# Splitting the operand of the two head sums of a time-mixing (RWKV) layer into a rounded and a low part

### What is the reference?

```python
kk = (k * k_k).astype(jnp.float32)
kk = kk / jnp.maximum(jnp.linalg.norm(kk, axis=-1, keepdims=True), 1e-12)
k = k * (1 + (a - 1) * k_a)
...
y = _wkv7_scan(r, decay, k, v, -kk, kk * a.astype(jnp.float32))
...
bonus = (jnp.sum(r * k * r_k, axis=-1, keepdims=True) * v).reshape(B, L, D_INNER)
```

### What was edited?

Three tiles in fp32r are added: `sum_hi`, `sum_lo` (128x272) and `ones_r` (128x128, a copy of the ones made once by ACT). ACT copies the operand of each head sum to `sum_hi`, DVE subtracts to make `sum_lo`, and PE makes two fp32r products in place of one fp32 product. PE waits for `rw_sum_lo`. The square is now linked, because the copy reads it. The bonus copy is in level 6 on ACT, the subtraction of the bonus behind `feats_last` in level 6 on DVE, that of the squares in level 1 ahead of the wait for the second product. For pair 0 both stand ahead of the loop. One semaphore is shared anew (`mix_hi_ready` for `yo_hi_ready`) with a matching count.

```diff
+        sum_hi = ctx.enter_context(nc.sbuf_tensor("sum_hi", [P, T2], F32R))
+        sum_lo = ctx.enter_context(nc.sbuf_tensor("sum_lo", [P, T2], F32R))
+        ones_r = ctx.enter_context(nc.sbuf_tensor("ones_r", [P, P], F32R))
...
                         if j == R_KK:
-                            pe.wait_ge(S("rw_kk2"), q + 1)
+                            pe.wait_ge(S("rw_sum_lo"), 2 * q + 1)
                         if j == R_BONUS:
-                            if q == 0:
-                                pe.wait_ge(S("rw_feats"), 1)
-                            else:
-                                pe.wait_ge(S("rw_step"), 7 * q - 1)
+                            pe.wait_ge(S("rw_sum_lo"), 2 * q + 2)
...
                     elif j in (R_KK, R_BONUS):
-                        ins = nc.tensor.matmul(b[:, 0:T2], C("ones64"), kk2 if j == R_KK else tk, start=True, stop=True)
+                        low = sum_lo[:, :]
+                        nc.tensor.matmul(b[:, 0:T2], ones_r[:, :], sum_hi[:, :], start=True, stop=False)
+                        ins = nc.tensor.matmul(b[:, 0:T2], ones_r[:, :], low, start=False, stop=True)
...
             def square_key(q):
                 act.wait_ge(S("proj_taken"), taken_n[0])
-                nc.scalar.activation(kk2, gin[:, q % 2, 2, :], ACT.Square, scale=V("rwkv_k_k_2", q)).then_inc(S("rw_kk2"), 1)
+                link(nc.scalar.activation(kk2, gin[:, q % 2, 2, :], ACT.Square, scale=V("rwkv_k_k_2", q)))
+                nc.scalar.activation(sum_hi[:, :], kk2, ACT.Copy).then_inc(S("rw_sum_hi"), 1)
+
+            def round_bonus(q):
+                if q == 0:
+                    act.wait_ge(S("rw_feats"), 1)
+                else:
+                    act.wait_ge(S("rw_step"), 7 * q - 1)
+                nc.scalar.activation(sum_hi[:, :], tk, ACT.Copy).then_inc(S("rw_sum_hi"), 1)
...
+            nc.scalar.activation(ones_r[:, :], C("ones64"), ACT.Copy)
             exponentials(0)
...
             split_rw(1, R_R)
+            round_bonus(0)
             for p in range(PAIRS):
...
                     keep_even(p, l)
+                    if l == LEVELS - 1 and p + 1 < PAIRS:
+                        round_bonus(p + 1)
...
+            def lower_sum(q, full, i):
+                dve.wait_ge(S("rw_sum_hi"), 2 * q + i + 1)
+                V_.tensor_tensor(sum_lo[:, :], full, sum_hi[:, :].bitcast(F32), ALU.subtract).then_inc(S("rw_sum_lo"), 1)
...
             for part in (feats_key, feats_decayed_key, feats_bonus):
                 part(0)
+            lower_sum(0, kk2, 0)
             feats_norm(0, 0)
             feats_norm(0, 1)
             feats_unit(0)
             feats_last(0)
+            lower_sum(0, tk, 1)
             lower_rw(1, R_K)
...
                         feats_unit(p + 1)
                         feats_last(p + 1)
+                        lower_sum(p + 1, tk, 1)
+                    elif ahead and l == 1:
+                        lower_sum(p + 1, kk2, 0)
                     dve.wait_ge(S("rw_delta"), 6 * p + l)
```

More of the change, by code:

```diff
@@ L2044, in round_yo @@
                 act.wait_ge(S("rw_pair_done"), b)
-                nc.scalar.activation(yo_hi[:, a:b, :], yo[:, a:b, :], ACT.Copy).then_inc(S("yo_hi_ready"), 1)
+                nc.scalar.activation(yo_hi[:, a:b, :], yo[:, a:b, :], ACT.Copy).then_inc(S("mix_hi_ready"), 1)
             act.wait_ge(S("half_bias_ready"), 1)
@@ L2815, in lower_yo @@
             def lower_yo(a, b, n):
-                dve.wait_ge(S("yo_hi_ready"), n)
+                dve.wait_ge(S("mix_hi_ready"), 4 + DT + n)
                 V_.tensor_tensor(yo_lo[:, a:b, :], yo[:, a:b, :], yo_hi[:, a:b, :].bitcast(F32), ALU.subtract).then_inc(S("yo_lo_ready"), 1)
```

### Where does the old version spend its time?

One profiled execution on the slowest core, in us unless ns is written; L12 is line 12 of the kernel. 1 busy time (PEld: TensorE's weight loads), 2 busy tenths in 40 slices (PEclk: granted clock), 3 DMA queues, 4 the chain that ended last, 5 costly groups with the idle time before them and its releaser, 6 DMA issues.

```text
span 1496.5 us, 27754 instructions
## 1 busy us (share of the span) xinstructions
PE 1441.4 (96%) x10892; PEld 1314.7 (88%) x10892; DVE 1024.6 (68%) x1960; ACT 906.0 (61%) x2120; POOL 59.0 (4%) x30
## 2 busy tenths in 40 slices
PE   7999988899999999898999999999999999999998
PEld 7898978888999999797888898989999888799986
DVE  4468674646778875787778777777777546567764
ACT  4467655656557775466666666666666545556653
POOL 1343100000000000000000000000000000000000
PEclk9999999999999999999999999999999999999999
DMA  8464532222545554332111101111111036333340
GB/s 347 172 203 141 195 125 101 85 85 85 170 156 183 198 169 166 144 116 85 54 58 58 57 30 57 58 58 48 39 57 57 29 124 229 130 117 121 114 134 35
DMA packets 27215, 171.68 MB, mean 115 GB/s; under 512 B 3760, under 2 KB 6224, under 8 KB 7248
## 3 DMA queue, kind: packets, MB, share of 16 engines
q1 hardware_dynamic: 25904, 168.81, 32.5%
q10 hardware_dynamic: 1184, 1.11, 0.2%
HBM read 168.84 MB, written 1.08 MB: 114 GB/s over the span
## 4 chain that ended last, share of the span: by engine, by line
PE 79%; DVE 11%; ACT 7%; issue 2%; DMA 0%; DVEq 0%; SPq 0%; ACTq 0%
PE bank L781 10%; PE bank L782 9%; PE bank L783 9%; PE bank L1144 3%; PE bank L1311 3%; PE bank L1327 3%; PE bank L765 2%; PE bank L1145 2%; PE bank L1146 2%; PE bank L1164 2%; PE bank L953 2%; DVE ring L2853 2%; PE bank L1304 1%; DVE ring_lo L683 1%; PE bank L1240 1%
## 5 line engine op out<-in xcount | busy, mean ns | idle before, releaser
L683 DVE TENSOR_TENSOR ring_lo<-ring,w_hi 128x1024 fp32r<-128x1024 f32 x122 | 150.1, 1235 | 92.0 <-ACT w_hi L1583 91.2
L683 DVE TENSOR_TENSOR ring_lo<-ring,w_hi_rw 128x1024 fp32r<-128x1024 f32 x126 | 153.5, 1221 | 48.2 <-ACT w_hi_rw L1583 47.0
L1583 ACT ACTIVATE w_hi<-ring 128x1024 fp32r<-128x1024 f32 x144 | 151.7, 1056 | 27.5 <-PE bank L783 14.3
L1583 ACT ACTIVATE w_hi_rw<-ring 128x1024 fp32r<-128x1024 f32 x126 | 132.5, 1054 | 38.1 <-PE bank L1500 15.7
L1551 ACT ACTIVATE arena<-bank 128x272 f32<-128x272 f32 (+3 forms) x173 | 70.2, 406 | 115.1 <-PE bank L783 49.6
L1144 PE MATMUL bank<-x_hi,w_hi_rw 128*128 128x272 f32 x384 | 130.6, 340 | 0.9
L1146 PE MATMUL bank<-x_hi,ring_lo 128*128 128x272 f32 x384 | 110.8, 289 | 0.0
L1145 PE MATMUL bank<-x_lo,w_hi_rw 128*128 128x272 f32 x384 | 110.7, 288 | 0.0
L781 PE MATMUL bank<-u_hi,w_hi 128*128 128x256 f32 x320 | 90.7, 283 | 1.5 <-DVE ring_lo L683 1.5
L782 PE MATMUL bank<-u_lo,w_hi 128*128 128x256 f32 x320 | 90.5, 283 | 0.0
L783 PE MATMUL bank<-u_hi,ring_lo 128*128 128x256 f32 x320 | 88.9, 278 | 0.0
(11 more groups left out here) (517 smaller groups left out, 4546.8 us busy)
## 6 DMA issues: line engine op xcount, KB each, us to landing
ring<-wstream SPq DMA_DIRECT2D x151, 1024.0 KB, 4.9
arena<-spread_norms SPq DMA_DIRECT2D x1, 2048.0 KB, 6.9
con<-consts SPq DMA_DIRECT2D x1, 2024.0 KB, 13.7
h<-xT SPq DMA_DIRECT2D x1, 1024.0 KB, 6.1
sq<-spread SPq DMA_DIRECT2D x1, 1024.0 KB, 6.1
arena<-spread SPq DMA_DIRECT2D x1, 1024.0 KB, 4.6
arena<-wlora ACTq DMA_DIRECT2D x1, 1024.0 KB, 9.5
out<-arena SPq DMA_DIRECT2D x4, 256.0 KB, 2.1
```

Of the source, the lines that this page charges most:

```text
L683: ops.tensor_tensor(lo, whole, hi.bitcast(F32), ALU.subtract).then_inc(S(signal), 1)
L1583: nc.scalar.activation(hi, whole, ACT.Copy).then_inc(S("w_hi_ready"), 1)
```

### How long did it take before?

| | |
|---|---|
| median of 3 runs | 1498.13 us (1496.17 to 1499.54) |
| the profiled execution's own time | 1498.26 us |
| its span | 1496.5 us |
| busy share: PE, weight loads, DVE, ACT | 96%, 88%, 68%, 61% |
| granted TensorE clock, mean over the span | 0.989 of full speed |
| the 16 RWKV pairs | about 676 us to 1180 us of the span |

### What happened to the run time?

The edit cost 1.0% of the run time.

The changed kernel took 1512.21 us (median of 4 runs, 1511.96 to 1513.54), the kernel before 1498.13 in the same series (3 runs, 1496.17 to 1499.54): ratio 1.010, 95% interval 1.0085 to 1.0114. It is slower by 14.1 us; the forecast was 13.5 more than before, 1511.5. All medians here are of fast runs: one slow run of the kernel before (1594.58 us) and one of e6 (6926.36 us) are left out.

The account below looks back on a forecast made before the run. DVE and ACT, not PE alone, were taken to hold the chain through a pair: 4.9 (DVE) + 6.7 (ACT) + 0.35 + 0.75 + 0.8 - 0 (PE) = +13.5 us on 1498.13, stated as 1511.5; range 1504 to 1516.5.

Parts of the forecast that it names:

- PE's share is not the bound of the pair: PE is busy 96% of the span, but about 12 of a pair's 31.5 us on the chain are not PE's.
- both covers: PE's 0.175 us per sum becomes wait: for ACT's L2095 at the key sum, at L1207 for the bonus.
- DVE's term: Bonus subtraction between L2813 and L2899 on the chain: 0.352 us in each of pairs 2 to 15, 4.9 us.
- ACT's term: Linked square and rounding copy between L2074 and L2088: 0.455 us in pairs 0 to 14, taken as 6.7 us.
- The first pairs: One-time costs: +0.8 us ahead of the loop, +0.35 in level 1 of pair 0, +0.75 in pair 1.
- the row of handovers: Ahead of pair 0, after L2813: ACT's copy (0.42), DVE's subtraction (0.43), two more signals (0.1) before PE starts, +0.95 us.
- PE as the bound: Rival: PE bounds all of the pair, additions are hidden and 0.175 us per sum gained, about 1492.6 us; 8%.
- one of the two additions is hidden: Rival: an unseen buffer or slot hides DVE's 4.9 or ACT's 6.7 us, giving 1505 to 1506.5 us; 10%.
- The lower clock: Rival: longer PE holes of about 0.9 us in each pair bring the clock down, over 1517 us; 4%.
- the things that the profile was to show: Signs: pair 32.3 us from 31.5, L1207's wait total 3.6 to about 15 us, PE's busy total falling.
- PE's gain is exactly nothing: PE's saving of 0.175 us for each of 32 sums, 5.6 us in all, taken as 0 at both sums.

Follow-up runs that it names:

- e6: Changed kernel with the copy of the squares later on ACT (as e3) and the bonus subtraction of pairs 1 to 15 on GpSimd; 1505.66 us.
- e4: Changed kernel with all its additions and waits, but each head sum made by one fp32 product as before; 1511.96 us.
- e1: Changed kernel with only the sum of key squares split, the bonus one fp32 product as before; 1506.66 us.
- e2: Changed kernel with only the bonus sum split, the key squares one fp32 product and the square not linked; 1506.15 us.
- e11: As e10, but the two sums of pair 0 left as single fp32 products; 1496.51 us.
- e12: Kernel before, nothing split, with two moves: bonus operand made in level 4 ahead of the wait, square in level 1; 1495.59 us.
- e9: As e3, with the bonus operand made in level 4 ahead of a wait and its subtraction on DVE where the operand was made before; 1499.00 us.
- e3: Changed kernel with the square not linked, its rounding copy moved on ACT to level 1 and its subtraction on DVE to level 2; 1505.36 us.
- e10: As e9, with the square itself moved to level 1, its copy to level 2, its subtraction to level 3; 1498.11 us.
- e5: Changed kernel with the bonus subtraction for pairs 1 to 15 moved from DVE to GpSimd; 1513.44 us.

### Why was the prediction right?

**PE's share is not the bound of the pair.** Right, and shown by e4, in which PE's savings were taken back at next to no cost (0.33 us in 14 rounds, nothing in the median round), by e1 and e2, in which each half alone loses, and by e11 against e12. The saving itself, forecast at 0.175 us a sum, is 0.2 where PE does not wait (e11), and both covers that the prediction named hold: the wait for ACT in level 4 for the key sum, DVE's run for the bonus.

**DVE's term.** Forecast 0.352 us a pair, 4.9 in all; e2 gives 0.345 (0.35 in one round). It is the place that counts: e9 does the subtraction in level 4, and the term is gone.

**ACT's term.** Forecast 0.455 a pair, 6.7 in all; e1 gives 0.48 (0.47 in one round), and e3 removes it. In the changed kernel the link shows as the square's full 0.53 us ahead of the copy at 925.71.

**The first pairs.** For these the forecast was 0.8 + 0.35 + 0.75 us besides the squares of two pairs at 0.8, 2.7 in all up to the turn of pair 1. The square of pair 0 starts at 680.43 before and 679.63 after; from it to the third turn of pair 1 it is 50.23 and 53.18: +2.95. Of this, 1.63 lie between the turns of pairs 0 and 1 (30.66 and 32.29 us), and PE's rows give them term by term, counted from the turn of pair 0. The transpose of level 2 starts at 4.22 before and 4.56 after: the 0.35 of level 1. The gram products of pair 1 start at 22.00 and 23.15: 0.8 more, where 0.75 was forecast. The turn is another 0.48 later: the square. The remaining 1.32 lie ahead of the turn of pair 0 (forecast 0.8 and a square). Ahead of pair 0, ACT and then DVE of the changed kernel:

```profile
688.41 0.43 ACT L1962 ACTIVATE sum_hi<-con 128x272 fp32r<-128x272 f32 x1 [3.69 <-DVE arena L2833]
...
688.87 0.44 DVE L2814 TENSOR_TENSOR sum_lo<-con,sum_hi 128x272 fp32r<-128x272 f32 x1 [0.49 <-ACT sum_hi L1962]
```

ACT waits for the last feature, DVE for ACT, and PE starts at 689.36: the row of handovers that was forecast at 0.95 us. e11, which leaves this part out, is 1.6 us under e10 in the medians, beside a forecast of 0.8 with bounds 0.4 and 1.6. The traces are sharper: from the square of pair 0 to the turn of pair 1 it is 51.92 us in e10 and 50.96 in e11, 0.96.

**The sum.** The pieces of the profiled spans (1496.5 and 1510.2, +13.7) are: -0.80 up to the square of pair 0, +2.95 to the turn of pair 1, +10.36 in the 14 rounds, +1.19 from the turn of pair 15 to the end. The forecast put 2.7 and 10.8 in the two middle ones and nothing outside. The pairs thus made +13.3, and the outer pieces, which nearly cancel, are of the size by which unedited stretches differ between executions. That the total came out within 1 us of the forecast is partly luck; that one round is 0.81 us longer, where 0.352 + 0.455 was forecast, is not.

**The rivals.** PE as the bound fell with e4 and e11. That one of the two additions is hidden fell with e1 and e2: both come out in full. The lower clock is no part of the result: the mean granted clock over the 14 rounds is 1.00 before and after.

**What was off.** Two of the things that the profile was to show did not come so. PE's busy total hardly fell (1441.4 to 1441.1): the durations of its products overlap and two fp32r ones show nearly as much as one fp32 product; only the step from start to start shows the savings. L1209's wait grew to 11.3 us and not to 15: PE spends part of DVE's delay in the new wait for `sum_lo` ahead of the bonus, 11.1 us in all behind the first one. And the forecast that PE's gain is exactly nothing was a little too strict: 0.02 us a pair over the 14 rounds of e4, 0.04 in one round of e11. The step of a pair came as said: 32.3 us from 31.5.

### What carries over to other kernels?

Where three engines are nearly level in a stage, the busy share names the fullest one and the chain of waits names the one that costs; here 0.81 us of work on engines that are busy 61 and 68% cost 0.81 us a pair, and 0.1 to 0.2 us less per product on an engine at 96% brought next to nothing. Before splitting an operand, look where the rounding and the subtraction would stand: the same instructions cost 14 us in runs that release PE (the changed kernel) and 1.3 us in waits (e9). When a product is made faster, ask what PE waits for next and whether that moves: here the key sum is followed by a table load on ACT, the bonus by DVE's masks, and neither starts earlier.

### What did the runs show of the hardware?

A GpSimd subtraction of two 128x272 tiles in SBUF (0.88 us) lengthened a VectorE product of two SBUF tiles that started 0.30 us after it from 0.44 to 0.88 us, in all 14 pairs from 690 to 1170 us of e5. Moving 0.35 us of VectorE work to an otherwise idle GpSimd therefore cost 0.44.

The granted TensorE clock fell to 0.50 inside the pairs in one of the 14 profiles (e1, 721 to 723 us), behind waits of PE of 1.34 and 0.31 us; with the same waits it stayed at 1.00 in the kernel before and the changed one.
